# Latent keys made transposed for two heads at a time, one plane of S5 taps, and more products of constants in the routing

**Profiler page.** One profiled execution on the slowest core, in us unless ns is written; L12 is line 12 of the kernel. 1 busy time (PEld: TensorE's weight loads), 2 busy tenths in 40 slices (PEclk: granted clock), 3 DMA queues, 4 the chain that ended last, 5 costly groups with the idle time before them and its releaser, 6 DMA issues.

```text
span 1007.3 us, 12765 instructions
## 1 busy us (share of the span) xinstructions
PE 877.9 (87%) x4443; PEld 440.5 (44%) x4443; DVE 423.5 (42%) x1081; ACT 246.7 (24%) x562; POOL 146.0 (14%) x385
## 2 busy tenths in 40 slices
PE   4699999999989998999789999999999987776960
PEld 1355556554445554545543444444444433332320
DVE  3585777824368755224831323222221321211226
ACT  4511033102257745203210111111111211111112
POOL 2402100220000000001011222122121321212210
PEclk9799999999999999999989999999999988879995
DMA  9952502545630140042949999999999999999946
GB/s 340 350 166 62 125 0 89 104 143 221 246 124 1 44 164 2 1 154 84 414 183 389 380 419 420 418 420 421 419 420 421 418 418 418 419 418 418 420 196 250
DMA packets 53125, 264.88 MB, mean 263 GB/s; under 512 B 11347, under 2 KB 13707, under 8 KB 26208
## 3 DMA queue, kind: packets, MB, share of 16 engines
q1 hardware_dynamic: 40320, 246.04, 60.8%
q0 software_dynamic: 12592, 18.29, 7.0%
q10 hardware_dynamic: 176, 0.05, 0.0%
HBM read 266.71 MB, written 22.26 MB: 287 GB/s over the span
## 4 chain that ended last, share of the span: by engine, by line
PE 44%; issue 38%; POOL 5%; DVE 5%; DMA 4%; ACT 2%; POOLq 1%; SPq 0%; DVEq 0%; ACTq 0%
PE PS L739 14%; PE PS L1000 6%; PE PS L926 4%; DMA BIG<-in_w_mod 3%; POOL held L588 2%; PE PS L933 2%; PE PS L649 2%; PE PS L704 2%; PE PS L963 2%; POOL BIG L597 2%; PE PS L972 1%; DMA BIG<-xh_d,gidx 1%; PE PS L1086 1%; PE PS L811 1%; PE PS L1080 1%
## 5 line engine op out<-in xcount | busy, mean ns | idle before, releaser
L739 PE MATMUL PS<-BIG 128*128 128x512 f32 (+2 forms) x352 | 139.8, 553 | 0.0
L739 PEld LDWEIGHTS PS<-BIG 128*128 128x128 f32 x352 | 64.2, 190 | 68.6 <-issue 68.3
L1167 PE MATMUL PS<-S5Z,QKV 128*128 128x512 f32 x192 | 83.4, 592 | 0.0
L1186 PE MATMUL PS<-BIG,GM 128*64 128x512 f32 x336 | 79.1, 614 | 3.4 <-DMA BIG<-in_moe_w 2.2
L1164 PE MATMUL PS<-BIG,QKV 128*64 128x512 f32 x288 | 65.9, 609 | 7.3 <-DMA BIG<-in_moe_w 5.5
L588 POOL TENSOR_TENSOR held<-held 1x1 f32<-1x1 f32 x147 | 26.9, 183 | 310.7 <-PE PS L1140 177.7
L2304 DVE TENSOR_TENSOR QKV<-PS,QKV 64x512 f32<-64x512 f32 x50 | 34.4, 688 | 72.9 <-PE PS L1186 39.2
L1157 PE MATMUL PS<-BIG,QKV 128*32 128x256 f32 x768 | 50.9, 419 | 15.6 <-DMA BIG<-in_moe_w 15.6
L1489 ACT ACTIVATE QKV<-PS,fcp 128x128 f32<-128x128 f32 x128 | 48.2, 457 | 59.7 <-PE PS L1140 59.7
L1000 PE MATMUL PS<-BIG 128*128 128x512 f32 x128 | 56.1, 595 | 0.0
L2284 DVE TENSOR_SCALAR QKV<-PS,fcp 128x128 f32<-128x128 f32 x128 | 43.7, 403 | 28.7 <-PE PS L1140 28.7
(11 more groups left out here) (481 smaller groups left out, 1169.3 us busy)
## 6 DMA issues: line engine op xcount, KB each, us to landing
BIG<-in_moe_w SPq DMA_DIRECT2D x84, 1024.0 KB, 23.2
BIG<-in_moe_w SPq DMA_DIRECT2D x21, 2048.0 KB, 25.3
S5Z<-in_moe_w SPq DMA_DIRECT2D x40, 1024.0 KB, 21.5
BIG<-in_w_mod SPq DMA_DIRECT2D x12, 2048.0 KB, 7.6
S5Z<-in_moe_w SPq DMA_DIRECT2D x10, 2048.0 KB, 23.9
BIG<-in_w_in SPq DMA_DIRECT2D x3, 2048.0 KB, 17.7
QKV<-in_x SPq DMA_DIRECT2D x8, 512.0 KB, 11.9
BIG<-in_w_out SPq DMA_DIRECT2D x2, 2048.0 KB, 11.9
```

What stands on the lines that cost most here:

```text
L739: ins = mm(dst[:, c0:width], hT[:, k, tok], wslot(n, width)[:, k, c0:width], start=(k == 0), stop=(k == KD - 1))
L1167: ins = mm(bank(2 + m), hgT[:, k, :], w13(side)[:, m, k, :], start=(k == 0), stop=(k == KD - 1))
L1186: ins = mm(PS[64 * n:64 * n + 64, 2560:3072], hidT[:, k % 2, 64 * (k // 2):64 * (k // 2) + 64], w2s(side)[:, k, 512 * n:512 * (n + 1)], st ...
```

**Timings so far.**

| what | value |
|---|---|
| median of 3 runs (lowest to highest) | 1010.13 us (1008.84 to 1011.76) |
| the profiled execution: its time / its span | 1009.05 us / 1007.3 us |
| TensorE busy, whole span | 877.9 us (87%) |
| 77 to 130 us: TensorE busy / granted clock / DMA share | 52.75 of 53 us / 1.00 / 0.39 |
| 130 to 215 us: the same | 83.02 of 85 us / 1.00 / 0.26 |
| 215 to 284 us: the same | 67.00 of 69 us / 1.00 / 0.68 |
| 284 to 478 us (attention, output projection): the same | 182.81 of 194 us / 0.97 / 0.17 |
| 478 to 510 us (routing): the same | 25.26 of 32 us / 0.83 / 0.83 |
| 540 to 980 us (experts): the same | 388.44 of 440 us / 0.95 / 0.99 |
| first product with w_ukv / first scores of the attention | 269.00 us / 284.33 us |

**Computes.**

```python
for direction in range(2):                       # S5, both directions, summed
    h_ctx = linear_scan(lam_bar, einsum("gpn,blgn->blgp", b_bar, uc), None, reverse)
    h_lat = linear_scan(lam_bar, einsum("gpn,blgn->blgp", b_bar, ul), h0, reverse)
    ys_lat.append(real(einsum("gnp,blgp->blgn", c_mat, h_lat)))
...
y = gelu(y); y = y * sigmoid(y @ w_glu + b_glu)
...
q = (rms_norm(cq, q_norm_g) @ w_uq)              # 4 heads of 64 + 32
kv = (rms_norm(ckv, kv_norm_g) @ w_ukv)          # 4 heads of 64 (key) + 64 (value)
q_rope = axial_rope(q_rope, cos, sin); kr = axial_rope(kr, cos, sin)
k = concatenate([k_nope, broadcast(kr, over the 4 heads)])
...
top-1 group, top-2 experts of each token; out += gate * (silu(h @ w1[e]) * (h @ w3[e])) @ w2[e]
```

**Change tried.** Latent keys: `wukv` is loaded with all keys' columns ahead of all values' columns. The keys of two heads are made transposed at once, from the weights as stationary operand (`kn`, four products of 512 or 256 columns), the values by token (`nv`, six products of 256 columns), so that the six turned tiles `ukv` fall away. The rotated part KR is turned once for all tokens (`turn_rope`, six transposes) and copied by ScalarE to the four heads (`kr`), ahead of the tanh in ScalarE's list. S5: both directions' taps go into one plane, on four column groups of TensorE; one tile TPL is built and multiplied, in the second direction. In the routing `warm(8)` replaces one `warm(3)`; `warm` multiplies constants into a bank that nobody reads. The core of the diff:

```diff
-        ksb = ZR[0:2 * GRP, 512:1536].rearrange("p (q m) -> p q m", q=NPAIR)
+        ksb = ZR[:, 512:512 + 2 * KW].rearrange("p (c m) -> p c m", c=2)
...
-        k_d = dram("k_d", [2, 2 * GRP, NPAIR, KW])
+        k_d = dram("k_d", [P, 2, KW])
...
-        ztiles += [("ukv", t) for t in range(NT)]
+        ztiles += [("kn", i) for i in range(4)] + [("nv", i) for i in range(3)]
         zi = {w: n for n, w in enumerate(ztiles)}
-        turns = [w for w in ztiles if w[0] in ("q", "k", "m", "uq", "ukv")]
+        turns = [w for w in ztiles if w[0] in ("q", "k", "m")] + [("kr", 0)] + [w for w in ztiles if w[0] == "uq"]
...
-            st(pool.memset(S5R[0:2 * GRP, 4096:4096 + 7 * NPAIR * GRP], 0.0))
-            st.settle()
-            kz = S5R[0:2 * GRP, 4096:4096 + 7 * NPAIR * GRP].rearrange("p (q m) -> p q m", q=NPAIR)
-            pool.dma_start(k_d[0][:, :, 0:7 * GRP], kz).then_inc(sem("kpad_clear"), 16)
-            pool.dma_start(k_d[1][:, :, 8 * GRP:15 * GRP], kz).then_inc(sem("kpad_clear"), 16)
...
-            small(wukv[:, :], a["mla_w_ukv"][0], "small_in")
+            for part in range(2):
+                small(wukv[:, MH * MN * part:MH * MN * (part + 1)].rearrange("p (h f) -> p h f", h=MH),
+                      a["mla_w_ukv"][0].rearrange("p (h s f) -> p s h f", h=MH, s=2)[:, part], "small_in")
...
-            pool.wait_ge(sem("kpad_clear"), 32)
-            for d in range(2):
-
-                pool.wait_ge(sem("ksb"), 2 * (d + 1))
-                lo = (7 if d == 0 else 0) * GRP
-                pool.dma_start(k_d[d][:, :, lo:lo + P], ksb).then_inc(sem("k_out"), 16)
-                pool.wait_ge(sem("k_out"), 16 * (d + 1))
-                pool.wait_ge(sem("bu"), 4 * (d + 1))
-                for i in range(CH):
-                    pool.dma_start(TPL[GRP * i:GRP * (i + 1)].rearrange("n (q g) m -> n q g m", g=2),
-                                   k_d[d].rearrange("(g n) q m -> n q g m", g=2)[:, :, :, GRP * i:GRP * i + P]).then_inc(
-                        sem("t_in"), 16)
+
+            pool.wait_ge(sem("ksb"), 3)
+            pool.dma_start(k_d, ksb).then_inc(sem("k_out"), 16)
+            pool.wait_ge(sem("k_out"), 16)
+            pool.wait_ge(sem("bu"), 8)
+            kv = k_d.rearrange("(x n) c m -> n c x m", n=GRP)
+            for i in range(CH):
+                pool.dma_start(TPL[GRP * i:GRP * (i + 1)].rearrange("n (c x) m -> n c x m", c=2),
+                               kv[:, :, :, GRP * i:GRP * i + P]).then_inc(sem("t_in"), 16)
...
-                    pe.wait_ge(sem("turned_out"), n - 1)
+                    pe.wait_ge(sem("turned_out"), n if turns[n - 1] == ("kr", 0) else n - 1)
...
+            def turn_rope():
+
+                n = ti[("kr", 0)]
+                pe.wait_ge(sem("qr"), n + 1)
+                pe.wait_ge(sem("turned_out"), n)
+                for t in range(NT):
+                    ins = tr(PS[0:MR, 2048 + t * P:2048 + (t + 1) * P], KR[:, t, :], ident)
+                ins.then_inc(sem("turned"), 1)
+
+            def project_latent(kind, i):
+                dst = z_bank((kind, i))
+                pe.wait_ge(sem("turned_out"), ti[("m", NT - 1)] + 1)
+                if kind == "kn":
+                    pr, half = divmod(i, 2)
+                    t0, nt = (0, 512) if half == 0 else (512, TOK - 512)
+                    ins = mm(dst[:, 0:nt], wukv[:, P * pr:P * pr + P], CKVT[:, t0:t0 + nt], start=True, stop=True)
+                else:
+                    for j in range(2):
+                        t = 2 * i + j
+                        ins = mm(dst[:, MH * MV * j:MH * MV * (j + 1)], CKVT[:, t * P:(t + 1) * P], wukv[:, MH * MN:],
+                                 start=True, stop=True)
+                ins.then_inc(sem("z"), 1)
...
-                    for j in range(4):
-                        q = 4 * c + j
-                        for r in range(2):
-                            ins = mm(PS[0:2 * GRP, 512 * (6 + c) + j * P:512 * (6 + c) + (j + 1) * P], BBar[:, r, q, :],
+                    for r in range(2):
+                        for j in range(4):
+                            q = 4 * c + j
+                            ins = mm(PS[32 * j:32 * j + 32, 512 * 6 + c * P:512 * 6 + (c + 1) * P], BBar[:, r, q, :],
                                      CL[:, r, q, k0:k0 + CH, :].rearrange("p k n -> p (k n)"),
                                      start=(r == 0), stop=(r == 1))
-                    ins.then_inc(sem("kk"), 1)
+                ins.then_inc(sem("kk"), 1)
...
-                    if c < 2:
-                        pe.wait_ge(sem("ksb"), 2 * d + c + 1)
-                    else:
+                    if c == 0:
+                        pe.wait_ge(sem("ksb"), 2 * d + 1)
+                    elif c >= 2:
...
-                pe.wait_ge(sem("t_in"), 16 * CH * (d + 1))
...
-                for q in range(NPAIR):
-                    for g2 in range(2):
-                        mm(bank(7 - g2, NCL, q * NCL), TPL[:, 2 * q + g2, :], UU[:, 2 * q + g2, NCC:NCH], start=(q == 0),
-                           stop=False, skip_group_check=True)
+                if d == 1:
+                    pe.wait_ge(sem("t_in"), 16 * CH)
+                    for q in range(NPAIR):
+                        for g2 in range(2):
+                            mm(bank(7 - g2, NCL, q * NCL), TPL[:, 2 * q + g2, :], UU[:, 2 * q + g2, NCC:NCH],
+                               start=(q == 0), stop=False, skip_group_check=True)
...
             mod_rows(1, 3, 6)
+            turn_rope()
             project("uq", 2)
             project("uq", 3)
             turn_tile(("uq", 2))
@@ -889,21 +904,16 @@
             mod_rows(2, 1, 7)
             turn_tile(("uq", 4))
             project("uq", 5)
-            project("ukv", 0)
+            project_latent("kn", 0)
+            project_latent("kn", 1)
             turn_tile(("uq", 5))
-            project("ukv", 1)
-            turn_tile(("ukv", 0))
             mod_rows(2, 2, 7)
-            project("ukv", 2)
-            turn_tile(("ukv", 1))
-            project("ukv", 3)
-            turn_tile(("ukv", 2))
-            project("ukv", 4)
-            turn_tile(("ukv", 3))
+            project_latent("kn", 2)
+            project_latent("kn", 3)
+            project_latent("nv", 0)
             mod_rows(2, 3, 7)
-            project("ukv", 5)
-            turn_tile(("ukv", 4))
-            turn_tile(("ukv", 5))
+            project_latent("nv", 1)
+            project_latent("nv", 2)
             turn_mod(2, 7)
...
-            warm(3)
+            warm(8)
...
-                elif kind == "ukv":
-                    ins = A(MKT[0:MQ, :, tok], src[0:MQ], ACT.Copy)
+                elif kind == "kr":
+                    act.wait_ge(sem("y_out"), 16 * CH)
+                    for h in range(MH):
+                        ins = A(MKT[MN:MQ, h, :], PS[0:MR, 2048:2048 + TOK], ACT.Copy)
...
-                if d == 1:
-                    act.wait_ge(sem("k_out"), 16)
-                for c in range(2):
-                    act.wait_ge(sem("kk"), 2 * d + c + 1)
-                    A(ksb[:, 4 * c:4 * c + 4, :].rearrange("p q m -> p (q m)"), PS[0:2 * GRP, 512 * (6 + c):512 * (7 + c)], ACT.Copy).then_inc(
-                        sem("ksb"), 1)
+                act.wait_ge(sem("kk"), d + 1)
+                taps = bank(6, 2 * P).rearrange("p (c m) -> p c m", c=2)
+                if d == 0:
+                    A(ksb[:, :, 7 * GRP:], taps, ACT.Copy).then_inc(sem("ksb"), 1)
+                else:
+                    A(ksb[:, :, 0:7 * GRP], taps[:, :, 0:7 * GRP], ACT.Copy).then_inc(sem("ksb"), 1)
...
             turn_out(("m", 5))
+            turn_out(("kr", 0))
             act.wait_ge(sem("gelu_in"), 1)
             A(yt1, yt1, ACT.Tanh, scale=math.sqrt(2.0 / math.pi)).then_inc(sem("tanh"), 1)
...
-            turn_out(("ukv", 0))
-            turn_out(("ukv", 1))
-            turn_out(("ukv", 2))
-            turn_out(("ukv", 3))
             mod_copy(2, 7)
-            turn_out(("ukv", 4))
-            turn_out(("ukv", 5))
...
+                if d == 1:
+                    dve.wait_ge(sem("ksb"), 2)
+                    both = ksb[:, :, 7 * GRP:8 * GRP]
+                    tt(both, both, bank(6, 2 * P).rearrange("p (c m) -> p c m", c=2)[:, :, 7 * GRP:], ALU.add).then_inc(
+                        sem("ksb"), 1)
...
+                elif kind == "kn":
+                    pr, half = divmod(t, 2)
+                    t0, nt = (0, 512) if half == 0 else (512, TOK - 512)
+                    for g in range(2):
+                        st(cp(MKT[0:MN, 2 * pr + g, t0:t0 + nt], src[MN * g:MN * (g + 1), 0:nt]))
                 else:
-                    s3 = src.rearrange("p (h f) -> p h f", h=MH)
-                    d3 = dst[:, 0:MH * MQ].rearrange("p (h f) -> p h f", h=MH)
-                    st(cp(d3[:, :, 0:MN], s3[:, :, 0:MN]))
-                    st(cp(d3[:, :, MN:], bc(KR[:, t, :], MH, 1)))
```

(22 more changed lines are left out.)

**Effect.** Run time went down by 0.61%.

The changed kernel took 1003.33 us in the median of 12 runs (1001.41 to 1006.82), against 1009.20 us before in 12 runs (1006.49 to 1013.09). The ratio is 0.9939, with a 95% interval of 0.9926 to 0.9951: some 6 us faster. The profiled execution took 1006.82 us and spans 1005.1 us; it is the longest of its kernel's 12, so stages are compared here, and not spans.

The account below looks back on a forecast made before the run. TensorE, busy almost without a gap from 77 to 284 us, was taken to set the end. Savings of 9.0 (S5), 3.4 (latent keys) and 1.5 (routing), minus 9 (tanh order), gave 5 us less: 1005 us, range 998 to 1010.5.

Parts of the forecast that it names:

- Latent keys: First `ukv` product to the scores, 15.3 us: no turn or round trip saves some 4.1 us, `turn_rope` adds about 0.7.
- S5: TensorE's taps fall from 3.68 to about 1 us, twice; one direction's TPL products, 3.68 us, fall away: 9.0 us less.
- The order of the tanh: KR's copies ahead of the tanh on ScalarE: TensorE stalls about 7 us, and a low-clock restart may cost 2 more.
- The routing: TensorE idled 5.5 us, then ran four narrow products below full clock; `warm(8)` fills most of that idle time: 1.5 us less.
- the experts' stream: After the stretch from 77 to 284 us: starts later by its own chain and only moves along.

**Why the prediction held, and where a term of it missed.**

The forecast was 1005 us with a range of 998 to 1010.5; the kernel took 1003.33 us (before: 1009.20 us, ratio 0.9939). The main cause: the S5 part took 8.7 us of work off TensorE, in a stretch where it is nearly always busy (202.8 of the 207 us from 77 to 284 us before); with that part alone the kernel took 1001.01 us against 1010.66 (ratio 0.9899). By the traces the latent keys saved another 3.7 us, but one order in ScalarE's list, which they brought with them, cost 7.5 us; with the latent part alone the kernel took 1015.08 us (ratio 1.005). The two parts measured alone add up to 5.2 us less, the whole change measured 5.9.

With only that order mended (KR's copies behind the tanh) the ratio to before went from 0.9939 to 0.9889 (0.9859 to 0.992). That can't be told from S5 alone, 0.9899 (0.9872 to 0.9927): the scores start 3.1 us earlier than with S5 alone, but a gain in time from the latent keys is not shown.

- **S5, forecast 9.0 us: 8.7 us.** The taps went to four column groups, 3.68 us to 1.08 us twice, and one of two multiplications with TPL, 3.68 us, fell away. With the S5 part alone the scores came 8.73 us earlier, and the ratio was 0.9899 (0.9872 to 0.9927). The forecast took the size from `mod_rows`, which already worked in that shape. The Trainium skill, "TensorE: Matmul & The Clock Gate", Part 3, says that products whose outputs lie in distinct column groups run concurrently, and gives 2.38 times for three of them at 512 columns. The trace agrees, with 3.68/1.08 = 3.4 times for four at 128 columns.
- **Latent keys, forecast 4.1 us less 0.7 us for `turn_rope`: 3.7 us less 0.7 us.** From `mod_rows(2, 0)` to the first scores it went from 31.70 to 28.00 us.
- **The order of the tanh, forecast a stall of about 7 us and 2 us at a low clock: 7.5 us together.** ScalarE copied the turned KR for 2.88 us, loaded its table for 1.28 us and only then did the tanh; VectorE waited 7.01 us for it with the evacuation of a `uq` tile queued behind; TensorE stood for 6.25 us and then ran at a granted clock of 0.55, so that two products took 2.77 us instead of 1.46. From the first `uq` product to the next rows it is 13.10 us instead of 5.56. The forecast was 1.5 us too dear, partly by the copies: estimated at 0.85 us each, they took 0.72 (2.88 us for the four). With the latent part alone the same 6.25 us stood in the trace and the kernel became slower, 1.005 of before (1.0034 to 1.0066): that part, in this order, costs more than it saves. The Trainium skill, "ScalarE: Activation LUTs", section "What ACT_TABLE_LOAD costs", states 186 ns and 0.833 ns per element for such a copy, less an overlap of some 93 ns in a row of them: an estimate of 3.02 us for four copies of 768 elements. The trace agrees to within 5%, with 2.88 us.
- **The routing, forecast 1.5 us: nothing.** This step failed. It took the idle time and slow clock of TensorE as a cost that eight products of constants would remove. In these traces VectorE's list set the pace there: from the routing's first count to the products behind the constants (the fill) it is 12.49 us before, with eight products, and with three put back into the changed kernel, and each time VectorE released the fill. Nor did the eight shorten the fill: its first half took 1.61 us behind eight products and 2.05 behind three, its second half 2.05 and 1.91, both together 3.68 and 3.69.

That the total came out close is partly luck: the stall was forecast 1.5 us too dear and the routing 1.5 us too good, and the two errors cancel. By the traces, counted from the first projection, the sum at the scores is 8.7 - 0.7 - 7.5 + 3.7 = 4.2 us, where the forecast had 3.4, and 4.9 with the routing. The measured 6 us (5.0 to 7.5 by the interval) is more. At the third block of rows for the experts, counted in the same way, the trace shows 5.4 us, since a wait for gathered rows there was shorter (before, then changed):

```profile
538.00 1.16 PE L1140 MATMUL PS<-CST,BIG 128*128 128x128 f32 x8 [2.26 <-DMA BIG<-xh_d,gidx]
```

```profile
533.16 1.16 PE L1150 MATMUL PS<-CST,BIG 128*128 128x128 f32 x8 [0.74 <-DMA BIG<-xh_d,gidx]
```

At the end of the span it is only 2.8 us (960.0 to 957.2), in two executions of which the changed one is the longest of its 12. From the first block's rows to that end it took 491.3 us before and 492.4 after, so the experts' stream moved along, as forecast, to about 1 us. What of these differences is the change and what is one execution's scatter stays open.

**What to carry to other kernels.**

On a busy TensorE, count the products that leave its list, and take the price of a new shape from a place in the same kernel that already has it. Then ask of every operation that moves to another engine what stands behind it in that engine's list: four copies of 0.72 us, placed one line too early, cost 7.5 us two engines further on, and moving that one line brought the scores 7.6 us nearer and the median some 5 us. Measure each part of a change alone: here one part alone was as fast as the best of the kernels with both. Filling an engine's idle time was worth nothing where another engine's list set the pace.

**What the runs showed of the hardware.**

TensorE's clock in the routing was not the same from kernel to kernel. Three lines of the kernel with KR's copies behind the tanh show the routing's first count, the eight products of constants ahead of the fill (the products behind them, which wait for VectorE), and three more ahead of the first block's rows.

```profile
480.32 0.41 PE L1101 MATMUL PS<-CST,S5Z 128*32 128x1 f32 x8 [2.87 <-DVE S5Z L2123]
...
487.83 7.54 PE L1096 MATMUL PS<-CST 128*128 128x384 f32 x16
...
503.07 4.20 PE L1096 MATMUL PS<-CST 128*128 128x384 f32 x6 [3.42 <-issue]
```

TensorE stood idle for 2.87 us ahead of the first count, and the granted clock from 481 to 495 us was 0.63. From the count to the eight products it took 7.51 us (4.81 in the changed kernel); the eight products of constants took 7.54 us instead of 5.43 and ended 1.2 us after VectorE had released the fill, so they held up its start. The fill then ran at a clock of 1.00 and took 1.86 us instead of 3.68, and ended 16.74 us after the count (16.17 in the changed kernel). With the S5 part alone, where three products stand in that place, TensorE stood idle for 2.86 us and took the same 7.51 us to the constants; there the fill started 13.74 us after the count (14.88 behind eight) and ended after 17.42 us. So at the low clock the eight products delayed the start of the fill, but not its end, against three; each is one execution.

The larger part of the 2.5 us that the routing lost came behind that. TensorE stood for 3.42 us, and from 503 to 509 us the clock was 0.50, its lower level. The three products of constants took 4.20 us instead of 2.20, and the first block's rows were turned only behind them. There, products meant to fill idle time held up the work behind them, by 2.0 us more than at the full clock.
